# One stream of expert rows over all steps of a two-layer mixer with product-key experts

## The diff under test

All expert rows form one stream. A `Slice` is the stretch of it that a step consumes; gathers run past its end (`ahead`: 8 or 16 rows, as far as the rows are routed), so a step begins with rows in its ring. Their semaphores outlive the steps. The last 16 rows of a block are consumed in the next step: attention steps after such a tail do them ahead of their first head (`A_START`). The first attention step of a layer takes 112 rows where it took 128, the modulation step 80 where it took 64, the last expert step 272 where it took 256. An attention head has 8 shares where it had 9, five ahead of its scaling and three behind it. The sum of a finished block is a generator whose pieces run between rows; clearing the accumulator gives way to a first multiplication that overwrites, and to `start=True` in TensorE. Expert ids are read in place, with two buffers. The diff, cut:

```diff
@@ -60,69 +60,106 @@
...
+LEAD = TOPK
+TAIL_SHARE = 16
...
 SHARES = {
-    8: (9, (8, 16, 24, 40), 8, 9),
+    8: (8, (8, 16, 24, 40), 8, 8),
     4: (7, (16, 32, 40, 52), 14, 8),
     5: (5, (16, 32, 36, 44), 20, 8),
 }
...
+    def place(self):
+        self.slot, self.landed, self.prev = [], [], []
+        user, count = [-1] * DEEP, [0] * DEEP
+        for i, S in enumerate(self.slices):
+            from_shallow = i == 0 or not self.slices[i - 1].deep
+            for r in range(S.start, S.end):
+                wide = S.deep and not (from_shallow and r < S.start + RING)
+                at = min(range(DEEP if wide else RING), key=lambda n: (user[n], n))
+                self.slot.append(at)
+                self.prev.append(user[at])
+                user[at] = r
+                count[at] += 16
+                self.landed.append(count[at])
...
+class Slice:
...
+    def __init__(self, stream, n, deep, routed, ahead):
+        self.stream, self.deep = stream, deep
+        self.start = stream.slices[-1].end if stream.slices else 0
+        self.end = self.start + n
+        self.n = n
+        self.limit = min(self.end + ahead, stream.JOB * routed)
+        J = stream.JOB
+        begins = [r // J for r in range(self.start, self.limit) if r % J == 0]
+        ended = [r // J for r in range(self.start, self.end) if r % J == J - 1]
+        assert len(begins) <= 1
+        self.begins = begins[0] if begins else None
+        self.ended = ended[0] if ended else None
+        self.at_end = self.ended is not None and stream.last(self.ended) + 1 == self.end
+        stream.slices.append(self)
     def target(self, share):
-        return min(len(self.order), len(self.order) * share // 256)
-    def landed(self, n):
-        return self.count[n]
+        return self.start + self.n * share // 256
...
+        JOBS = [(L, b) for L in range(DEPTH) for b in range(NBLK)]
+        FULL = [(PH, 1)]
+        BESIDE_INPUTS = [(1, 1)] * NLAT + [(PH - NLAT, 1)]
+        BESIDE_CONTEXT = [(2, TOPK), (1, 1), (PH - 3, 1)]
+        stream = Stream([BESIDE_INPUTS if b == 0 else BESIDE_CONTEXT if b == NBLK - 1 and L + 1 < DEPTH else FULL for L, b in JOBS])
...
-        def last_sum(dve, tiles):
+        def last_sum(dve, j, tiles):
             link = chain(dve, end_chain)
-            link(dve.tensor_tensor(acc[:, :], acc[:, :], acc_ps, ALU.add))
+            r = stream.last(j)
+            dve.wait_ge(used_dve, by_dve[r])
+            dve.wait_ge(used_pe, by_pe[r])
+            ins = dve.tensor_tensor(acc[:, :], acc[:, :], acc_ps, ALU.add)
+            ins.then_inc(acc_free, 1)
+            dve.wait_ge(acc_free, j + 1)
+            yield
+            yield
             dve.wait_ge(end_in, 64)
             link(dve.tensor_tensor(acc[:, :], acc[:, :], tiles[1], ALU.mult))
+            yield
             link(dve.scalar_tensor_tensor(acc[:, :], tiles[0], ALPHA, acc[:, :], ALU.mult, ALU.add))
-            layer_norm(link, dve, acc[:, :], tiles[2], tiles[3], tiles[0], st12e, mve, vee[:, :], rstde[:, :],
-                       end_var, end_rstd, 1).then_inc(end_done, 1)
+            yield
+            link(dve.bn_stats(st12e[:, 0, :], acc[:, 0:512]))
+            link(dve.bn_stats(st12e[:, 1, :], acc[:, 512:1024]))
+            link(dve.bn_aggr(mve[:, :], st12e[:, :, :].rearrange("p a n -> p (a n)")))
+            dve.tensor_scalar_add(vee[:, :], mve[:, 1:2], EPS).then_inc(end_var, 1)
+            for _ in range(8):
+                yield
+            dve.wait_ge(end_rstd, 1)
+            link(dve.tensor_scalar(acc[:, :], acc[:, :], mve[:, 0:1], rstde[:, :], ALU.subtract, ALU.mult))
+            yield
+            link(dve.tensor_tensor(acc[:, :], acc[:, :], tiles[2], ALU.mult))
+            yield
+            dve.tensor_tensor(tiles[0], acc[:, :], tiles[3], ALU.add).then_inc(end_done, 1)
...
-        def experts_vector_ended(dve, E):
-            if E is not None and E.begin:
-                if E.ended is not None:
-                    last_sum(dve, ended_tiles)
-                    dve.wait_ge(end_done, 1)
-                dve.memset(acc[:, :], 0.0).then_inc(acc_zero, 1)
...
+        def experts_gpsimd(pool, S):
+            if S is None:
...
+            pow_due = [S.ended is not None and not S.at_end]
+            def rows(share):
+                t = S.target(share)
+                while pool_at[0] < S.limit and stream.prev[pool_at[0]] < t:
+                    r = pool_at[0]
+                    j, kind, h, k = rows_of[r]
+                    if r == stream.first(j):
+                        pool.wait_ge(ids_in, 16 * (j + 1))
+                    p = stream.prev[r]
+                    if p >= 0:
+                        _, q, _, qk = rows_of[p]
+                        if on_pe(q, qk):
+                            pool.wait_ge(used_pe, by_pe[p])
                         else:
-                            pool.wait_ge(used_dve, E.by_dve[r - E.slots])
+                            pool.wait_ge(used_dve, by_dve[p])
                     pool.indirect_dma_start(
-                        slot(E, r), None, a["peer_u"] if kind == "u" else a["peer_v"],
-                        bass.IndirectOffsetOnAxis(ap=eid_s[:, h % 4, k:k + 1], axis=0)).then_inc(gath[r % E.slots], 16)
-                    at[0] += 1
-            gather_until(E.slots)
-            def rows(share):
-                gather_until(E.target(share) + E.slots)
+                        row_tile(r), None, a["peer_u"] if kind == "u" else a["peer_v"],
+                        bass.IndirectOffsetOnAxis(ap=eid_e[:, j % 2, h * TOPK + k:h * TOPK + k + 1], axis=0)).then_inc(gath[stream.slot[r]], 16)
+                    pool_at[0] += 1
+                    if pow_due[0] and pool_at[0] == stream.last(S.ended) + 1 + RSTD_AT:
+                        pow_due[0] = False
+                        last_sum_rstd(pool)
+            rows(0)
             def finish():
                 rows(256)
-                if E.end:
+                if S.at_end:
                     last_sum_rstd(pool)
+                assert not pow_due[0] and pool_at[0] >= S.end
             return rows, finish
...
+        def experts_tensor(pe, S):
...
+                        opens = h == 0 and k == 0
+                        if opens and j:
+                            pe.wait_ge(acc_free, j)
+                        pe.wait_ge(gath[stream.slot[r]], stream.landed[r])
+                        pe.wait_ge(diag_done, by_pe[r])
                         for c in range(2):
-                            last = pe.matmul(acc_ps[:, c * 512:(c + 1) * 512], diag[:, (E.by_pe[r] - 1) % DIAGS, :],
-                                             slot(E, r)[:, c * 512:(c + 1) * 512], start=False, stop=False, skip_group_check=True)
+                            last = pe.matmul(acc_ps[:, c * 512:(c + 1) * 512], diag[:, (by_pe[r] - 1) % DIAGS, :],
+                                             row_tile(r)[:, c * 512:(c + 1) * 512], start=opens, stop=False, skip_group_check=True)
                         last.then_inc(used_pe, 1)
-                    at[0] += 1
+                    pe_at[0] += 1
...
                     if not on_pe(kind, k):
-                        dve.wait_ge(gath[r % E.slots], E.landed(r))
+                        dve.wait_ge(gath[stream.slot[r]], stream.landed[r])
                         if kind == "u":
-                            if k == 0 and h >= 2:
...
+                            if k == 0 and g >= 2:
+                                dve.wait_ge(gelu_sel, g - 1)
+                            if r == stream.first(j):
+                                dve.wait_ge(e_in, 32 * (j + 1))
+                            if r in x2_needed:
+                                dve.wait_ge(x2_copied, x2_needed[r])
+                            dve.tensor_tensor_reduce(out=row_tile(r), in0=row_tile(r), in1=x2, scale=1.0, scalar=0.0,
+                                                     op0=ALU.mult, op1=ALU.add, accum_out=dots[:, g % 2, k:k + 1]).then_inc(used_dve, 1)
+                        elif h == 0 and k == 1:
+                            if ending[0] is not None:
+                                for _ in ending[0]:
+                                    pass
+                                ending[0] = None
+                                dve.wait_ge(end_done, 1)
+                            dve.tensor_scalar_mul(acc[:, :], row_tile(r), wsel[:, g % 2, k:k + 1]).then_inc(used_dve, 1)
                         else:
-                            if at[1]:
-                                dve.wait_ge(acc_zero, 2)
-                                at[1] = False
-                            if E.by_dve[r] > 1:
-                                dve.wait_ge(used_dve, E.by_dve[r] - 1)
-                            dve.scalar_tensor_tensor(acc[:, :], slot(E, r), wsel[:, h % 2, k:k + 1], acc[:, :],
+                            dve.wait_ge(used_dve, by_dve[r] - 1)
```

(191 more changed lines are left out.)

139 lines of the change are left out of this document (64 added, 75 removed).

## The program it belongs to

```python
def peer_ffn(h, p):
    def one_block(xb):                      # 128 tokens
        q = (xb @ p['peer_w_q']).reshape(TOKEN_BLOCK, PEER_HEADS, 2, PEER_HALF)
        s = jnp.einsum('thpd,pnd->thpn', q, p['peer_sub_keys'], preferred_element_type=jnp.float32)
        sv, si = lax.top_k(s, PEER_TOPK)
...
        fv, fi = lax.top_k(cand, PEER_TOPK)
        eid = jnp.take_along_axis(cid, fi, -1)
        gate = jax.nn.softmax(fv, -1)
        act = jax.nn.gelu(jnp.einsum('thkd,td->thk', p['peer_u'][eid], xb, preferred_element_type=jnp.float32))
        return jnp.einsum('thk,thkd->td', (gate * act).astype(xb.dtype), p['peer_v'][eid])

def trunk_layer(x, cond, p, token_mixer):
    sh1, sc1, g1, sh2, sc2, g2 = modulation(cond, p['w_ada'], p['b_ada'])
    outs, state = token_mixer(x * (1 + sc1) + sh1, p)
    x = layer_norm(ALPHA * x + g1 * merge_groups(outs, p['out_norm_g'], p['w_out']), p['ln1_g'], p['ln1_b'])
    x = layer_norm(ALPHA * x + g2 * peer_ffn(x * (1 + sc2) + sh2, p), p['ln2_g'], p['ln2_b'])
    return x, state
```

## Baseline

| what | value |
|---|---|
| median of 3 runs | 5283.75 us (5277.81 to 5296.46) |
| profiled execution, its own time | 5288.38 us |
| span of the profile | 5286.6 us |
| TensorE / VectorE / GpSimd / ScalarE busy | 57% / 65% / 53% / 12% |
| DMA | 1690.09 MB, 320 GB/s over the span |
| queue of the gathers | 1353.39 MB, 67.7% of the 16 engines |
| granted TensorE clock | 0.757 |

### Its profile

The page is one execution under the profiler, slowest core; times in us unless marked ns, Lnnn a source line. Parts: engine busy times, 40 slices in busy tenths (PEclk is TensorE's granted clock), DMA queues, the critical chain, the costliest instruction groups (busy, mean ns, idle before and its releaser), DMA issues. The chain is left out here.

```text
span 5286.6 us, 34528 instructions
## 1 busy us (share of the span) xinstructions
PE 3032.0 (57%) x9560; PEld 1575.4 (30%) x9560; DVE 3434.8 (65%) x6877; ACT 633.4 (12%) x1577; POOL 2815.9 (53%) x2837
## 2 busy tenths in 40 slices
PE   7638766366356546547554676645554663565354
PEld 1423344134133223311232333423332331332111
DVE  1255467677776866773568555667686677769775
ACT  0101121120121111000110001111111201211000
POOL 1116645366466646644654564445664664665675
PEclk8768868678678767778777786777776886787676
DMA  8447778789899988989896878769898998998998
GB/s 337 159 184 247 250 281 339 292 334 390 309 346 356 352 328 329 393 313 368 325 361 259 307 242 305 286 259 348 343 377 316 337 391 305 339 358 345 355 404 322
DMA packets 439839, 1690.09 MB, mean 320 GB/s; under 512 B 53120, under 2 KB 66496, under 8 KB 427568
## 3 DMA queue, kind: packets, MB, share of 16 engines
q0 software_dynamic: 370528, 1353.39, 67.7%
q1 hardware_dynamic: 69120, 334.49, 16.4%
HBM read 1660.02 MB, written 33.95 MB: 320 GB/s over the span
## 5 line engine op out<-in xcount | busy, mean ns | idle before, releaser
L571 PE MATMUL ps<-ring,diag 128*128 128x512 f32 x1456 | 875.8, 747 | 844.8 <-ACT diag L545 748.7
L502 POOL DMA_INDIRECT ring<-in_peer_u,eid_s x728 | 785.8, 1079 | 596.0 <-DVE dots L603 360.0
L502 POOL DMA_INDIRECT ring<-in_peer_v,eid_s x728 | 737.8, 1013 | 487.1 <-PE ps L571 217.7
L502 POOL DMA_INDIRECT W<-in_peer_v,eid_s x552 | 570.4, 1033 | 349.7 <-issue 125.9
L571 PE MATMUL ps<-W,diag 128*128 128x512 f32 x1104 | 618.8, 698 | 234.2 <-DMA W<-in_peer_v,eid_s 164.6
L603 DVE CUSTOM_DVE_ANT_0 ring<-ring,ps 128x1024 f32<-128x1024 f32 x552 | 658.4, 1217 | 142.4 <-DMA ring<-in_peer_u,eid_s 139.5
L603 DVE CUSTOM_DVE_ANT_0 W<-W,ps 128x1024 f32<-128x1024 f32 x552 | 655.6, 1217 | 102.0 <-DMA W<-in_peer_u,eid_s 100.7
L571 PEld LDWEIGHTS ps<-ring,diag 128*128 128x128 f32 x1456 | 320.7, 235 | 1296.8 <-issue 1126.0
L502 POOL DMA_INDIRECT W<-in_peer_u,eid_s x552 | 540.5, 979 | 292.6 <-DVE dots L603 130.1
L613 DVE SCALAR_TENSOR_TENSOR acc<-ring,wsel,acc 128x1024 f32<-128x1024 f32 x364 | 474.2, 1303 | 99.1 <-DMA ring<-in_peer_v,eid_s 69.5
L613 DVE SCALAR_TENSOR_TENSOR acc<-W,wsel,acc 128x1024 f32<-128x1024 f32 x276 | 354.8, 1286 | 50.0 <-DMA W<-in_peer_v,eid_s 24.7
(11 more groups left out here) (212 smaller groups left out, 3311.5 us busy)
## 6 DMA issues: line engine op xcount, KB each, us to landing
W<-in_w_q SPq DMA_DIRECT2D x40, 2048.0 KB
W<-in_w_ada SPq DMA_DIRECT2D x24, 2048.0 KB
W<-in_w_out SPq DMA_DIRECT2D x10, 4096.0 KB, 30.5
W<-in_w_in SPq DMA_DIRECT2D x16, 2048.0 KB, 10.1
ring<-in_peer_u,eid_s POOLq DMA_INDIRECT x728, 6.7
ring<-in_peer_v,eid_s POOLq DMA_INDIRECT x728, 6.3
toep<-mod_rows SPq DMA_DIRECT2D x20, 512.0 KB, 8.7
aux<-mod_rows SPq DMA_DIRECT2D x19, 512.0 KB, 5.7
```

The source lines that it names most:

```text
L502: pool.indirect_dma_start(slot(E, r), None, a["peer_u"] if kind == "u" else a["peer_v"], bass.IndirectOffsetOnAxis(ap=eid_s[:, h % 4, k:k ...
L571: last = pe.matmul(acc_ps[:, c * 512:(c + 1) * 512], diag[:, (E.by_pe[r] - 1) % DIAGS, :], slot(E, r)[:, c * 512:(c + 1) * 512], start=Fal ...
```

## Expected

It took DMA to bound the kernel where expert rows run beside attention, and VectorE the top-16 selection. Terms 150 + 50 + 27 - 12 + 5 + 10 gave 230 us, taken as about 190: 5095 us, range 5020 to 5185.

## On the chip

Change in run time: -0.41%.

The changed kernel takes 5267.54 us (median of 15 runs, 5249.95 to 5276.87) where the kernel before, timed beside it, takes 5287.44 us: a ratio of 0.9959, 95% interval 0.9948 to 0.997. The forecast of 5095 us, with a range from 5020 to 5185, was missed by far.

What follows compares the result with a forecast made beforehand.

Steps and rivals of the forecast that it cites:

- the barrier as a place that transfers cross for nothing: Around each barrier: sixteen rows gathered across it fill DMA idle for about 15 us, their consumption fills VectorE's 28.77 us wait.
- The way to a slower end that it named: Whole kernel: gathers delaying steps' own loads, block-sum pieces delaying rows, plus 32 moved rows, outweigh filled idle; 5310 us, chance 0.04.
- Input steps, forecast 27 us faster in all: Nine input steps, bound by their own chain at DMA share 0.73: perhaps 3 us gained each, 27 us.
- the sum of 230 us: Whole kernel: gains and losses of all step kinds added, 150 + 50 + 27 - 12 + 5 + 10 us.
- Full attention steps, forecast 25 us each: Six full attention steps: fewer rows in heads and routing, no stop of the gathers; 25 us gained each, 150 us.
- The two first attention steps, forecast 50 us: First attention step of each layer: 16 rows fewer and a filled ring, 25 us gained each, 50 us.
- Modulation, forecast +12: Modulation step: 16 more rows cost 22 us, less 10 for its barrier, so 12 us longer.
- Context step: Second layer's context step: a gain of about 10 us.
- last step: Last expert step: takes 16 more rows but starts with them landed, about 5 us shorter.
- The discount of 40 us for loads delayed by prefetched rows: Step openings: prefetched rows delay the spilled inputs, so the 230 us gain is taken as about 190.

## Looking back

### Why the prediction was wrong

**The main cause.** Every step of this kernel ends with a DRAIN of GpSimd, an instruction of its queue that the barrier waits for, and the DRAIN ends only after the gathers in flight have landed: 1.3 to 1.7 us after the last of them at the end of each of the nine input steps with expert rows, 0.9 to 3.3 us after it at the other steps that gather ahead. Gathers issued ahead for the next step therefore don't run across the barrier; the barrier waits for them. In the changed kernel the DRAIN ends behind all other engines by 8.6 to 9.0 us in each input step, 12.2 in the modulation step, 7.0 in each layer's first attention step, about 13.6 in five of the full attention steps and 2.9 in the sixth, 175 us in all. With the input and modulation steps kept from gathering ahead, and nothing else changed, the kernel took 5161.19 us where the changed kernel took 5267.54. With only the DRAIN gone it took 5176.01, while the same edit left the kernel before at 5282.39. With both it took 5108.21.

**The step that failed: the barrier as a place that transfers cross for nothing.** The prediction priced what prefetched rows fill and never what a row in flight costs at a step's end. The way to a slower end that it named, gathers that hold up a step's own loads, was near, but it gave the whole of it 4 chances in 100, and it isn't what happened at a step's start: with the DRAIN in place the loads that open a step weren't late. The trace before already had the sign, at the end of its second input step:

```profile
L812 POOLq DRAIN  x1: 7989/7989/7989, 493.3 to 493.3; - x1
...
L812 SPq DRAIN  x1: 7/7/7, 502.3 to 502.3; - x1
```

GpSimd's DRAIN took 8.0 us there and ended 1.0 us ahead of SyncE's, the last, so a few later gathers were enough to make it the last.

**Input steps, forecast 27 us faster in all: 104.2 us slower.** They had nothing to fill. Their own work comes ahead of the first expert row, and eight gathers issued after the barrier land within that time; with no rows ahead VectorE's first dot product followed its predecessor without a wait. Of the 11.4 us that eight gathers ahead cost the second input step, 2.8 are its own last store, which lands 6.6 us after its issue and not 3.9, and 8.6 the DRAIN behind it. With the DRAIN gone 5.4 us come back and not 8.6, since the next step's first load then lands behind the gathers: TensorE starts on it 3.6 us later. This one term is off by 131 us, of the 218 by which the sum of 230 us missed the 12.0 measured over the steps.

**Full attention steps, forecast 25 us each: 18.6 measured.** The rows in the ring did what they were to do: up to where the other engines are done, the six steps are 25.6 to 34.4 us shorter than before, 30.5 on average, more than was forecast. The DRAIN then takes 11.8 us of it on average. In the step that gathers 8 rows ahead, not 16, it ends 2.9 us behind the others, and this step gained 29.9 us where the other five gained 12.0 to 20.7. In the changed kernel without any gather ahead in any step a full attention step took 451.5 us; with gathers ahead in attention steps only, 438.0; with the DRAIN gone too, 430.2.

**The two first attention steps, forecast 50 us: 20.1.** They have 16 rows fewer, but their end is where 16 gathers wait to land, 7 us each: with no gathers ahead anywhere they took 580.1 us together, 34.8 fewer than before.

**Modulation, forecast +12: +32.6.** The 16 rows more that it works off cost 27.0 us with no gathers ahead anywhere (218.4 against 191.4), where the sum had 22. The eight rows in its ring at its start gave 6.8 back (211.6), where the sum had 10 for its barrier. The gathers in flight at its end cost 12.4, which the sum had at nothing.

**Context step (10 forecast, 8.5 measured) and last step (5 forecast, 8.5 measured).** The sizes are near. For the last step that proves little: without rows in its ring it took 366.7 us and with them 348.2, but the kernel before with its DRAIN taken away took 347.5 there, by one trace each.

**The discount of 40 us for loads delayed by prefetched rows** priced something that doesn't happen here. VectorE's wait for the first head's load ends 28.2 to 28.8 us into the six full attention steps before, and 26.0 to 28.6 after. In the second of them, after:

```profile
1463.11 0.69 DVE L1393 SCALAR_TENSOR_TENSOR big<-ps,toep 128x512 f32<-128x512 f32 x1 [9.87 <-DMA band<-in_c_band]
```

The wait is 9.87 us where it was 28.77, since VectorE works off rows of the ring in it. The load is late only where the DRAIN is taken away (33.9 us into the step): the DRAIN keeps the gathers out of the next step's loads and is paid at the step's end.

What stays open: what the DRAIN does in the 0.9 to 3.3 us after the last landing, and why it is longer at attention and modulation steps than at input steps.

### What to carry to other kernels

Before you prefetch across a barrier, look at what the barrier waits for: find GpSimd's DRAIN at the step's end, its end against the last of the other engines, and the last DMA traffic. If it ends within a microsecond of them, gathers put behind it lengthen the step. Look also at the step's own last store: two gathers in flight were enough to delay its landing by 2.7 us. Prefetch only where the next step's start really lacks rows (here attention steps, not input steps), or synchronise the steps by semaphores that outlive them, with no DRAIN in between.

### What the runs showed of the hardware

GpSimd's DRAIN at the end of a block covers its gathers in flight. At 32 of the 36 ends of input steps with expert rows, in the kernels before and after and in those with none or two gathers ahead, it ended 1.35 to 1.36 us after the last gather had landed, at the other four 1.4 to 1.7 us after, whether that gather took 4.9 or 8.0 us to land. In full attention steps it ended 2.5 us after the last landing, with 16 gathers in flight when the other engines were done as well as in the kernel before, where all had landed by then; in the one step with 8 gathers ahead, 2.2 us after. It has a length of its own too: at the end of the second layer's context step, with the last gather issued 40 us before and landed 6.0 us after its issue, it still took 5.1 us:

```profile
L1174 POOLq DRAIN  x1: 5082/5082/5082, 2925.0 to 2925.0; - x1
```

GpSimd's DRAIN in the barrier right behind the block's took 47 ns. The DRAINs of VectorE and TensorE at an input step's end took 1.3 and 3.4 us.

The time until a small load lands went from 3.7 to 6.9 us (median) with eight gathers of 0.5 MB issued ahead of it, less than the 10 us that eight such gathers take at the 402 GB/s that they reached at an attention step's end (an estimate from the two figures). A store of 0.2 MB at the step's end went from 3.8 to 6.7 us (median).
